# A decoder block on one core: queries first from x by channels, delta-rule queries later, attention logits in three passes

## The chip, the core and the metric

The kernel runs on one core of a Trainium2 chip. A core has TensorE (matrix products and transposes, into PSUM), VectorE, ScalarE and GpSimd for the rest, and SyncE, which here only issues loads; each has its own queue of instructions, worked off in the order of the program, and they wait for each other by semaphores. SBUF is the memory on the chip, 128 partitions wide. The profile writes PE, DVE, ACT, POOL and SP for the five. The metric is the time of one execution on the device in microseconds (us), lower is better. The inputs lie in device memory at the start and the output is there at the end; what the host does to lay out inputs beforehand isn't in the time.

## The reference

One block of a decoder on 256 tokens of 1024 channels, all in float32. With `rmsnorm(x, w) = x * rsqrt(mean(x^2) + 1e-6) * w`:

```
h    = rmsnorm(x, norm1_w)
proj = h @ w_in
(gq, gk, gv, gz, ga, gb, nq, nkv, ngate, mgate) = split(proj)
y_a  = gated_deltanet(gq, gk, gv, gz, ga, gb, ...)
y_b  = native_sparse_attention(nq, nkv, ngate, ...)
gate_a, gate_b = split(sigmoid(mgate))
x = x + (gate_a * (y_a @ w_proj_a) + gate_b * (y_b @ w_proj_b)) @ w_out
h2 = rmsnorm(x, norm2_w)
x = x + (silu(h2 @ w_gate) * (h2 @ w_up)) @ w_down
```

The gated delta rule has 8 heads of 128: gq, gk and gv (1024 columns each) go through a causal convolution of four taps and silu, q and k are normed to length 1 (`x * rsqrt(sum(x^2) + 1e-6)`), then a triangular system is solved for each block of tokens. The sparse attention has 8 query heads of 128 in 2 groups: `q = rmsnorm(nq, q_norm_w)`, so a factor on all of h for one token changes q only through the 1e-6; keys and values are used in three ways, compressed (a two-layer perceptron on blocks of 32 tokens, with 8 MB of first-layer weights), selected, and in a window. The logits of the last two are `q @ k` of 128 queries by up to 256 keys, twice for each head and each half of the tokens: 16 units.

## The kernel before

**Weights as chunks.** Some 99 MB of traffic are mostly weights. They are worked off as 1 MB chunks in the order of `weight_chunks` (L52): gk, gq, gv (four chunks each, 0 to 11), kc and vc (columns for the compression), then the compression's `cmpk` chunks between `nq` chunks, then sv, wv, cmpv, gz (the z gate), and after them the merge, the output and the channel mixer. A chunk is loaded by SyncE into one of three buffers `raw[0..2]` (some nq chunks into `raw_ahead`), and, but for cmpk and cmpv, split in two: `w_hi` is the value rounded to the faster matmul format f32r (ScalarE, `split_hi`, L668) and `w_lo` what is left (VectorE, `split_lo`, L1058; its operands are `raw` and `w_hi`). There are two buffers for each half of a split (`w_hi` and `w_lo` 0 and 1), so a split waits until TensorE has done the chunk before the last. `three` (L1593) makes a product in three passes, hi by hi, hi by lo, lo by hi. A full chunk is 48 matmuls of 128x256 or 24 of 128x512, in two halves; `stream_ps` has two banks.

**The order is written out by hand.** TensorE, ScalarE, VectorE and GpSimd each have a loop over slots n (chunk numbers) and, within one, over two halves. In each slot stand the splits for the next chunk, the copies of the last chunk out of PSUM, and single steps that tables put there: `STAGE_AT` says at which half the delta rule's stages kt, vt, gram, kq, X4 ... o1 start, `SOLVES` where VectorE solves the diagonal blocks, `MISC_SLOTS` where small products of the attention stand (W2_V is the second layer for the values, ALL_OC the compressed attention's output), `TURN_Q` the turning of the queries (eight transposes each). What is late in one engine's queue makes everything behind it late.

**The start.** SyncE loads x by tokens (`x_sb`, two tiles of 512 KB), then the identity matrix, chunk 0 in three parts and chunks 1 and 2 in halves. VectorE and ScalarE make the mean squares and factors of the rows, VectorE `xn_sb`; TensorE, after constant matmuls (`keep_busy`, L1612), transposes it, and h by channels (`h_hi` and `h_lo`) is made out of PSUM. GpSimd issues the loads of the small vectors as rows (`rows_a`, `rows_b`), TensorE turns them after chunk 0, and VectorE copies them to `cols_a` (taps of the convolution) and `cols_b` (norm weights and the position term of the compression).

**The convolutions.** For a gk, gq or gv chunk ScalarE copies the product to `cin` and, with the last tap, to `cacc`; VectorE adds the other taps (`conv`, six operations, L1181); ScalarE makes silu (`conv_step`, L844) into kT, qT or vT; for kT and qT GpSimd squares it (`csq`, L575) and TensorE sums over the channels (`head_sums`, L1790, in slots 6 and 10). An nq chunk needs only eight squares with sums and two copies, on ScalarE. The stage kq is qT by kT, with VectorE taking it out under the mask ET (L1216).

**The logits.** `unit(i)` (L1941) makes, for one head and one half of the tokens, the logits of selected and window keys (`ksT`, `kwT`, L1950) with plain 32-bit matmuls, and the three engines do the softmax and the values around it, 16 units over the slots from gz2 on.

## Time and profile before

| | us |
|---|---|
| median of three runs (lowest, highest) | 559.23 (557.43, 561.15) |
| profiled execution, as a whole | 559.03 |
| its span, first to last instruction | 557.2 |
| TensorE busy in the span | 547.5 (98%) |
| VectorE busy | 396.8 (71%) |
| ScalarE busy | 305.0 (55%) |
| GpSimd busy | 69.7 (13%) |
| DMA traffic | 98.97 MB, mean 178 GB/s |

The rows further down are lines of that one profiled execution, so sums are made against its 559.03 us, of which 1.8 us lie around the span. "Idle before, releaser" says how long the engine stood still ahead of the instruction and whose end ended it. The ends of matmuls are modelled and overlap the next start, so steps of TensorE are best read from start to start; at the granted clock of 1.00 TensorE runs at 2.4 GHz. The chain that ended last is TensorE for 85% of the span and VectorE for 10%.

### The profile page before, as it was taken

The page shows a single profiled execution, that of the slowest core. Times are in us where ns is not written, and L with a number is a line of the kernel's source. Part 1 is how long each engine was busy: PE and PEld are TensorE (multiplying, and loading weights), DVE is VectorE, ACT ScalarE, POOL GpSimd, SP SyncE. Part 2 cuts the span into 40 slices and gives each one's busy share as a digit, 9 for nine tenths or more (in the row PEclk, how much of TensorE's full clock was granted, in tenths as well). Part 3 has the DMA queues.
Part 4 walks back from the last instruction along what each step waited for, and adds up shares of the span by engine and source line. Part 5 has one row for each costly group of instructions (what it writes and reads, how often), then busy time and mean ns, then how long its engine had stood idle before and what let it go on. Part 6 is the DMA issues. An engine that isn't in the chain of part 4 may idle for free.

```text
span 557.2 us, 9253 instructions
## 1 busy us (share of the span) xinstructions
PE 547.5 (98%) x3583; PEld 472.6 (85%) x3583; DVE 396.8 (71%) x649; ACT 305.0 (55%) x528; POOL 69.7 (13%) x107
## 2 busy tenths in 40 slices
PE   8999999999999999999999999999999999999996
PEld 8999999877777897788888888988888888888884
DVE  6879879976578737998886557567665766665763
ACT  6767669436445646656565343655545454545450
POOL 4221211683410000052000000000000000000000
PEclk9999999999999999999999999999999999999999
DMA  9945766455995352253544465755665766665622
GB/s 302 257 150 165 248 197 227 154 188 177 254 273 183 122 195 75 87 179 115 154 149 150 162 213 163 200 171 152 184 193 173 205 182 196 190 188 170 208 76 76
DMA packets 95467, 98.97 MB, mean 178 GB/s; under 512 B 5125, under 2 KB 75688, under 8 KB 95296
## 3 DMA queue, kind: packets, MB, share of 16 engines
q1 hardware_dynamic: 93168, 94.68, 55.1%
q0 software_dynamic: 1968, 2.64, 2.4%
q10 hardware_dynamic: 288, 1.05, 0.6%
q8 instruction: 29, 0.48, 0.4%
q14 instruction: 14, 0.11, 0.1%
HBM read 96.67 MB, written 1.84 MB: 177 GB/s over the span
## 4 chain that ended last, share of the span: by engine, by line
PE 85%; DVE 10%; ACT 2%; issue 2%; DMA 1%; DVEq 0%; ACTq 0%
PE ps L1596 17%; PE ps L1598 17%; PE ps L1597 17%; PE ps L1710 14%; PE ps L1713 7%; PE ps L1815 4%; DVE w_lo L1058 3%; PE ps L1601 3%; PE ps L1685 1%; PE ps L1975 1%; ACT w_hi L668 1%; DVE sc L1387 1%; DVE s_nm L1388 1%; PE ps L1950 1%; PE ps L1832 1%
## 5 line engine op out<-in xcount | busy, mean ns | idle before, releaser
L1058 DVE TENSOR_TENSOR w_lo<-raw,w_hi 128x2048 fp32r<-128x2048 f32 x74 | 170.6, 2306 | 99.0 <-ACT w_hi L668 98.9
L668 ACT ACTIVATE w_hi<-raw 128x2048 fp32r<-128x2048 f32 x74 | 141.5, 1913 | 73.5 <-PE ps L1598 64.9
L1710 PE MATMUL ps<-h_both,w_hi 128*128 128x512 f32 x352 | 122.7, 397 | 0.3 <-issue 0.2
L1713 PE MATMUL ps<-h_both,w_lo 128*128 128x256 f32 x352 | 91.2, 280 | 0.3 <-DVE h_both L1084 0.3
L1710 PEld LDWEIGHTS ps<-h_both,w_hi 128*128 128x128 f32 x352 | 63.8, 188 | 14.1 <-issue 1.5
L1713 PEld LDWEIGHTS ps<-h_both,w_lo 128*128 128x128 f32 x352 | 66.4, 189 | 4.0 <-issue 0.6
L1596 PE MATMUL ps<-w_hi,h_both 128*128 128x512 f32 x160 | 65.3, 408 | 0.1
L1598 PE MATMUL ps<-w_hi,h_both 128*128 128x512 f32 x160 | 62.6, 391 | 0.0
L1597 PE MATMUL ps<-w_lo,h_both 128*128 128x512 f32 x160 | 62.5, 391 | 0.0
L1596 PE MATMUL ps<-h_both,w_hi 128*128 128x256 f32 x208 | 59.5, 286 | 0.0
L1598 PE MATMUL ps<-h_both,w_lo 128*128 128x256 f32 x208 | 58.8, 283 | 0.0
L1597 PE MATMUL ps<-h_both,w_hi 128*128 128x256 f32 x208 | 58.8, 283 | 0.0
L1596 PEld LDWEIGHTS ps<-h_both,w_hi 128*128 128x128 f32 x208 | 39.9, 192 | 1.7 <-issue 1.7
L1597 PEld LDWEIGHTS ps<-h_both,w_hi 128*128 128x128 f32 x208 | 39.9, 192 | 0.0
L1598 PEld LDWEIGHTS ps<-h_both,w_lo 128*128 128x128 f32 x208 | 39.9, 192 | 0.0
L1596 PEld LDWEIGHTS ps<-w_hi,h_both 128*128 128x128 f32 x160 | 30.1, 188 | 8.2 <-issue 2.1
L1598 PEld LDWEIGHTS ps<-w_hi,h_both 128*128 128x128 f32 x160 | 30.0, 188 | 6.7
L1181 DVE SCALAR_TENSOR_TENSOR cacc<-cin,cols_a,cacc 128x256 f32<-128x256 f32 x72 | 35.0, 553 | 0.0
L1597 PEld LDWEIGHTS ps<-w_lo,h_both 128*128 128x128 f32 x160 | 30.1, 188 | 5.4
L1596 PE MATMUL ps<-w_hi,g_hi 128*128 128x512 f32 x88 | 34.4, 390 | 0.0
L1598 PE MATMUL ps<-w_hi,g_lo 128*128 128x512 f32 x88 | 34.3, 390 | 0.0
L1597 PE MATMUL ps<-w_lo,g_hi 128*128 128x512 f32 x88 | 34.3, 389 | 0.0
(383 smaller groups left out, 950.2 us busy)
## 6 DMA issues: line engine op xcount, KB each, us to landing
raw<-in_w_in SPq DMA_DIRECT2D x29, 1024.0 KB, 5.2
raw<-in_w_gate SPq DMA_DIRECT2D x22, 512.0 KB, 4.0
raw<-in_w_up SPq DMA_DIRECT2D x22, 512.0 KB, 5.3
raw<-in_w_down SPq DMA_DIRECT2D x11, 1024.0 KB, 4.9
raw<-in_cmp_w SPq DMA_DIRECT2D x8, 1024.0 KB, 6.6
raw<-in_w_proj_a SPq DMA_DIRECT2D x4, 1024.0 KB, 5.1
raw<-in_w_proj_b SPq DMA_DIRECT2D x4, 1024.0 KB, 5.0
raw<-in_w_out SPq DMA_DIRECT2D x4, 1024.0 KB, 5.1
```

Source lines behind the costliest of these rows:

```text
L668: nc.scalar.activation(w_hi[s % NSPL][:], raw[RAW_OF[n]][:], ACT.Copy).then_inc(hi_done, 1)
L1058: nc.vector.tensor_tensor(w_lo[s % NSPL][:], raw[RAW_OF[n]][:], w_hi[s % NSPL][:].bitcast(f32), ALU.subtract).then_inc(lo_done, 1)
L1181: ins = nc.vector.scalar_tensor_tensor(acc, src[:, a, j:j + SEQ], tap(k, a, j), acc, ALU.mult, ALU.add)
L1387: link(nc.vector.scalar_tensor_tensor(s, lg, col["rn"][:, h, t:t + 1], bg, ALU.mult, ALU.add))
L1388: nc.vector.tensor_reduce(scol["nm"][:, 2 * (i % 3):2 * (i % 3) + 2], s, AX.X, ALU.max, negate=True).then_inc(s_done, 1)
L1596: pe.matmul(bank, lhs(lh), rhs(rh), start=start, stop=False)
L1597: pe.matmul(bank, lhs(lh), rhs(rl), start=False, stop=False)
L1598: return pe.matmul(bank, lhs(ll), rhs(rh), start=False, stop=stop)
L1601: return pe.transpose(o, i, ident[0:n, 0:n])
L1710: cross = lambda stop: pe.matmul(banks[part][:], hi[:, k, part * P:(part + 1) * P], h_both[:, :, k, :], start=(k == 0), stop=stop)
L1713: end = pe.matmul(banks[part][:, 0:SEQ], lo[:, k, part * P:(part + 1) * P], h_hi[:, k, :], start=False, stop=False)
L1815: mm = lambda q, lhsT, rhs, start=True, stop=True: pe.matmul(b4[:, q, :], lhsT, rhs, start=start, stop=stop)
```

## The change

Four parts.

1. *Queries of the attention first.* The four nq chunks come first, gk, gv after them. The host hands x in transposed (`x_t`), and SyncE loads it by channels (`x_ch`) in three parts between the four tiles of chunk 0. ScalarE makes `xw_hi`, VectorE `xw_lo` of x times norm1_w; the nq chunks use these. The row factor is made meanwhile: GpSimd squares x and folds it (`xsq`), TensorE sums it (`input_sums`, after the first half of chunk 1), VectorE makes the factor (`input_factor`), TensorE spreads it to rows (`input_rows`), ScalarE copies those, VectorE multiplies (`xn_ch`), ScalarE and VectorE make h_hi and h_lo, for which chunk gk0 waits. The 1e-6 of the query's norm is corrected in VectorE's rsqrt of `rn`, which stands at (wv1, 0) and no longer at (cmpv1, 0). The small vectors come as columns from the host, by two GpSimd DMAs behind the squares and one of ScalarE.
2. *Delta-rule queries between the compression chunks.* gq0 to gq3 stand where nq0 to nq3 stood; their convolutions, silu, squares (`csq_q`, on GpSimd behind its DMAs of Db and DTb), sums (slot sv1) and rsqrt follow there, and stage kq goes from (cmpk1, 1) to (sv1, 1).
3. *Logits in three passes.* `unit` uses `three` with `q_hi`, `q_lo`, `k_hi` and `k_lo`, both kinds of keys in one instruction (`keysT`). The operands are made in the slot gz1 (`logit_operands`).
4. Counts of semaphores and places in SBUF follow.

Its core as a diff:

```diff
-    out = [("gk", i) for i in range(4)] + [("gq", i) for i in range(4)] + [("gv", i) for i in range(4)]
-    out += [("kc", 0), ("vc", 0), ("cmpk", 0), ("cmpk", 1), ("nq", 0), ("nq", 1), ("cmpk", 2), ("nq", 2), ("nq", 3), ("cmpk", 3)]
+    out = [("nq", i) for i in range(4)] + [("gk", i) for i in range(4)] + [("gv", i) for i in range(4)]
...
-AHEAD = (AT["nq", 0], AT["nq", 2])
+AHEAD = (AT["gq", 0], AT["gq", 2])
...
-STAGE_AT = {("vc", 0, 0): "kt", ("vc", 0, 1): "vt", ("cmpk", 0, 1): "gram", ("cmpk", 1, 1): "kq",
+STAGE_AT = {("vc", 0, 0): "kt", ("vc", 0, 1): "vt", ("cmpk", 0, 1): "gram", ("sv", 1, 1): "kq",
...
-SOLVES = {(AT["nq", 1], 1): 0, (AT["nq", 2], 0): 1}
+SOLVES = {(AT["gq", 1], 1): 0, (AT["gq", 2], 0): 1}
+SUMS_K, SUMS_Q = AT["gv", 2], AT["sv", 1]
+SILU_AT = {n + 2 - (n + 1 == FIRST_STAGE_SLOT): k for k, n in enumerate(CONVS)}
...
+            load_x(0, slice(0, 2))
+            load_tile(0)
+            load_tile(1)
+            load_x(1, slice(2, 4))
+            load_tile(2)
+            load_tile(3)
+            load_x(2, slice(4, KT))
...
+            for part in range(2):
+                k0 = part * KT // 2
+                if part == 0:
+                    pool.wait_ge(x_part[0], 16)
+                    pool.wait_ge(x_part[1], 16)
+                else:
+                    pool.wait_ge(x_part[2], 16)
+                link(nc.gpsimd.tensor_tensor(xsq[:, k0:k0 + 4, :], x_ch[:, k0:k0 + 4, :], x_ch[:, k0:k0 + 4, :], ALU.mult))
+                link(nc.gpsimd.tensor_tensor(xsq[:, k0:k0 + 2, :], xsq[:, k0:k0 + 2, :], xsq[:, k0 + 2:k0 + 4, :], ALU.add))
+                nc.gpsimd.tensor_tensor(xsq[:, k0, :], xsq[:, k0, :], xsq[:, k0 + 1, :], ALU.add).then_inc(squares_done, 1)
+            pool.wait_ge(squares_done, 2)
+            pool.dma_start(cols_b[:, ROW_N2:], vector_cols[:, ROW_N2:]).then_inc(cols_in, 16)
+            pool.dma_start(cols_a[:], conv_cols).then_inc(cols_in, 16)
...
+            squares(qT, csq_q, 8)
...
             for k in range(KT):
+                act.wait_ge(x_part[min(k // 2, 2)], 16)
+                nc.scalar.activation(xw_hi[:, k, :], x_ch[:, k, :], ACT.Copy, scale=cols_b[:, ROW_N1 + k:ROW_N1 + k + 1]).then_inc(xw_hi_done, 1)
+                if k < KT // 2:
+                    act.wait_ge(raw_tile[k], 16)
+                    nc.scalar.activation(w_hi[0][:, 2 * k:2 * k + 2, :], raw[0][:, 2 * k:2 * k + 2, :],
...
+            def logit_operands():
+                act.wait_ge(g_mm, stage_use("v1", NB - 1) + 1)
+                act.wait_ge(m_out, TURN_KW + 1)
+                nc.scalar.activation(k_hi[:], keysT[:], ACT.Copy).then_inc(k_hi_done, 1)
+                act.wait_ge(nq_out, 4)
+                for p in range(2):
+                    nc.scalar.activation(q_hi[:, 4 * p:4 * p + 4, :], nqT[:, 4 * p:4 * p + 4, :], ACT.Copy).then_inc(q_hi_done, 1)
...
+            for k in range(KT):
+                dve.wait_ge(xw_hi_done, k + 1)
+                nc.vector.scalar_tensor_tensor(xw_lo[:, k, :], x_ch[:, k, :], cols_b[:, ROW_N1 + k:ROW_N1 + k + 1], xw_hi[:, k, :].bitcast(f32),
+                                               ALU.mult, ALU.subtract).then_inc(xw_lo_done, 1)
+                if k < KT // 2:
+                    dve.wait_ge(*((first_hi, k + 1) if k < KT // 2 - 1 else (hi_done, 1)))
+                    nc.vector.tensor_tensor(w_lo[0][:, 2 * k:2 * k + 2, :], raw[0][:, 2 * k:2 * k + 2, :], w_hi[0][:, 2 * k:2 * k + 2, :].bitcast(f32),
+                                            ALU.subtract).then_inc(first_lo, 1)
             split_lo_halves(1)
-            dve.wait_ge(pre_pe, 3)
+
+            def input_factor():
+                dve.wait_ge(in_sums, 1)
+                link(nc.vector.tensor_scalar(xv[:, 0], ps[7][:, 0:TT], 1.0 / D_MODEL, EPS, ALU.mult, ALU.add))
+                link(nc.vector.tensor_scalar(xv[:, 1], xv[:, 0], RSQ_C, None, ALU.mult))
+                rsqrt(xv[:, 2], xv[:, 1], xv[:, 3], in_rstd)
+
+            def scale_input():
+                dve.wait_ge(in_rows_out, 1)
+                for k in range(KT):
+                    nc.vector.scalar_tensor_tensor(xn_ch[:, k, :], x_ch[:, k, :], cols_b[:, ROW_N1 + k:ROW_N1 + k + 1], in_rows[:],
+                                                   ALU.mult, ALU.mult).then_inc(xn_done, 1)
+
+            def input_low():
+                for p in range(2):
+                    dve.wait_ge(h_hi_done, 4 * p + 4)
+                    nc.vector.tensor_tensor(h_lo[:, 4 * p:4 * p + 4, :], xn_ch[:, 4 * p:4 * p + 4, :], h_hi[:, 4 * p:4 * p + 4, :].bitcast(f32),
+                                            ALU.subtract).then_inc(h_lo_done, 4)
+
+            dve.wait_ge(cols_in, 32)
             link(nc.vector.tensor_scalar(wk[:], cols_b[:, ROW_KN:ROW_KN + 3], cols_b[:, ROW_QN:ROW_QN + 1], DH ** -0.5, ALU.mult, ALU.mult))
             link(nc.vector.tensor_scalar(zw[:], cols_b[:, ROW_GDN:ROW_GDN + 1], 0.5, None, ALU.mult))
...
+            def logit_operands():
+                dve.wait_ge(k_hi_done, 1)
+                dve.wait_ge(m_out, TURN_KW + 1)
+                nc.vector.tensor_tensor(k_lo[:], keysT[:], k_hi[:].bitcast(f32), ALU.subtract).then_inc(k_lo_done, 1)
+                dve.wait_ge(m_pe, LOGITS_C + 1)
+                dve.wait_ge(nq_out, 4)
+                for p in range(2):
+                    dve.wait_ge(q_hi_done, p + 1)
+                    nc.vector.tensor_tensor(q_lo[:, 4 * p:4 * p + 4, :], nqT[:, 4 * p:4 * p + 4, :], q_hi[:, 4 * p:4 * p + 4, :].bitcast(f32),
+                                            ALU.subtract).then_inc(q_lo_done, 1)
+
...
+            def input_sums():
+                pe.wait_ge(squares_done, 2)
+                for t in range(TT):
+                    for part in range(2):
+                        last = pe.matmul(ps[7][:, t:t + 1], xsq[:, part * KT // 2, t * P:(t + 1) * P], ones[:, 0:1], start=(part == 0), stop=(part == 1))
+                last.then_inc(in_sums, 1)
...
+                        pe.wait_ge(k_lo_done, 1)
+                    if h % 4 == 0 and t == 0:
+                        pe.wait_ge(q_lo_done, h // 4 + 1)
+                    three(((q_hi, q_lo), (k_hi, k_lo)), log_ps[:].rearrange("p (a c) -> p a c", a=2)[:, :, 0:w],
+                          lambda q: q[:, h, t * P:(t + 1) * P], lambda k: k[:, h // 4, :, 0:w], True, True).then_inc(l_mm, 1)
```

**What moves in VectorE's queue, first slots.** The rows are instructions in the order of the queue, with line, operation, output and inputs, shape and the semaphores waited for; `w_lo_55` is the low half for chunk 1, `w_lo_54` that for chunk 2. Before, from the low half of chunk 1 on:

```order
L1046 TENSOR_TENSOR w_lo_55<-raw_50,w_hi_53 128x1024 [waits early_hi]
L1046 TENSOR_TENSOR w_lo_55<-raw_50,w_hi_53 128x1024 [waits hi_done]
L1131 COPY cols_b<-ps 128x77 [waits pre_pe]
L1132 COPY cols_a<-ps 128x96 [waits dve_step]
L1133 TENSOR_SCALAR wk<-cols_b 128x3
L1134 TENSOR_SCALAR zw<-cols_b 128x1 [waits dve_step]
L1046 TENSOR_TENSOR w_lo_54<-raw_51,w_hi_52 128x1024 [waits early_hi,dve_step]
L1046 TENSOR_TENSOR w_lo_54<-raw_51,w_hi_52 128x1024 [waits hi_done]
```

In the changed kernel:

```order
L1135 SCALAR_TENSOR_TENSOR xw_lo<-x_ch,cols_b,xw_hi 128x256 [waits xw_hi_done] x4
L1088 TENSOR_TENSOR w_lo_55<-raw_50,w_hi_53 128x1024 [waits early_hi]
L1088 TENSOR_TENSOR w_lo_55<-raw_50,w_hi_53 128x1024 [waits hi_done]
L1162 TENSOR_SCALAR wk<-cols_b 128x3 [waits cols_in]
L1163 TENSOR_SCALAR zw<-cols_b 128x1 [waits dve_step]
L1088 TENSOR_TENSOR w_lo_54<-raw_51,w_hi_52 128x1024 [waits early_hi,dve_step]
L1088 TENSOR_TENSOR w_lo_54<-raw_51,w_hi_52 128x1024 [waits hi_done]
L1145 TENSOR_SCALAR xv<-ps 128x2 [waits in_sums]
```

Ahead of the low halves of chunk 1 stand four pieces of xw_lo, and `wk`, still ahead of the low halves of chunk 2, now waits for the two loads of columns (`cols_in`) where before it followed two copies from PSUM; `xv`, the row factor, comes behind them.

**What moves in VectorE's queue between the compression chunks.** `w_lo_55<-raw_49` is the low half of nq3 before and of gq3 now, `w_lo_54<-raw_51` that of sv0; the rows of `sub_x` are the second solve. Before:

```order
L1290 TENSOR_REDUCE sub_t<-sub_x 128x4x4
L1058 TENSOR_TENSOR w_lo_55<-raw_49,w_hi_53 128x2048 [waits hi_done,raw_in0,dve_step]
L1286 TENSOR_TENSOR sub_x<-sub_m,sub_t 128x512
L1290 TENSOR_REDUCE sub_t<-sub_x 128x8x8 [waits dve_step]
L1286 TENSOR_TENSOR sub_x<-sub_t 128x512 [waits dve_step]
L1290 TENSOR_REDUCE sub_t<-sub_x 128x8x8 [waits dve_step]
L1298 COPY sub_tt<-sub_t 128x256 [waits solved]
L1058 TENSOR_TENSOR w_lo_54<-raw_51,w_hi_52 128x2048 [waits hi_done,raw_in2]
L1058 TENSOR_TENSOR w_lo_55<-raw_49,w_hi_53 128x2048 [waits hi_done,raw_in0]
```

In the changed kernel:

```order
L1100 TENSOR_TENSOR w_lo_55<-raw_49,w_hi_53 128x2048 [waits hi_done,raw_in0]
L1314 TENSOR_TENSOR sub_x<-sub_m,sub_t 128x512
L1318 TENSOR_REDUCE sub_t<-sub_x 128x8x8 [waits dve_step]
L1314 TENSOR_TENSOR sub_x<-sub_t 128x512 [waits dve_step]
L1318 TENSOR_REDUCE sub_t<-sub_x 128x8x8 [waits dve_step]
L1326 COPY sub_tt<-sub_t 128x256 [waits solved]
L1100 TENSOR_TENSOR w_lo_54<-raw_51,w_hi_52 128x2048 [waits hi_done,raw_in2]
L1209 SCALAR_TENSOR_TENSOR cacc_150<-cin_130,cols_a,cacc_150 128x256 [waits copied]
L1209 SCALAR_TENSOR_TENSOR cacc_150<-cin_130,cols_a,cacc_150 128x256
L1209 SCALAR_TENSOR_TENSOR cacc_150<-cin_130,cols_a,cacc_150 128x256 [waits dve_step] x4
L1209 SCALAR_TENSOR_TENSOR cacc_151<-cin_131,cols_a,cacc_151 128x256 [waits copied]
```

Between the low halves of sv0 and sv1 stand two convolutions (each begins with a row that waits for `copied`). Those of gq0 and gq1 stand likewise ahead of and behind the first solve.

**What moves in the queues of ScalarE and VectorE around gz1.** ScalarE before, from the last rows of stage v1 on (`kwT` are the window keys, `gate_t` the tanh of a half of gz1, `kn` a stage's output):

```order
L878 ACTIVATE Db<-ps,cols 128x128 [waits act_step] x2
L893 ACTIVATE kwT<-ps,wk 128x2x2x128 [waits m_pe]
L800 ACTIVATE gate_t<-ps 128x512 [waits half_done]
L886 ACTIVATE kn<-kT 128x512 [waits g_out1]
L886 ACTIVATE kn<-kT 128x512 [waits g_out2]
```

ScalarE in the changed kernel:

```order
L902 ACTIVATE Db<-ps,cols 128x128 [waits act_step] x2
L917 ACTIVATE keysT<-ps,wk 128x2x2x128 [waits m_pe]
L949 ACTIVATE k_hi<-keysT 128x1024 [waits m_out,g_mm]
L952 ACTIVATE q_hi<-nqT 128x1024 [waits nq_out]
L952 ACTIVATE q_hi<-nqT 128x1024
L823 ACTIVATE gate_t<-ps 128x512 [waits half_done]
L910 ACTIVATE kn<-kT 128x512 [waits g_out1]
```

Three roundings of 128x1024 stand ahead of `gate_t`. VectorE before, from the end of stage o1 on (`zs` is the z gate times its sigmoid part, read out of the bank of a gz half):

```order
L1233 SCALAR_TENSOR_TENSOR kT<-ps,cols,Db 128x128
L1320 SCALAR_TENSOR_TENSOR hid<-hid,ps 128x64 [waits hid_th]
L1321 TENSOR_SCALAR hid<-hid 128x64 [waits dve_step]
L1442 SCALAR_TENSOR_TENSOR zs<-gate_u,ps 128x512 [waits zt]
L1058 TENSOR_TENSOR w_lo_55<-raw_50,w_hi_53 128x2048 [waits hi_done,raw_in1]
```

VectorE in the changed kernel:

```order
L1261 SCALAR_TENSOR_TENSOR kT<-ps,cols,Db 128x128
L1348 SCALAR_TENSOR_TENSOR hid<-hid,ps 128x64 [waits hid_th]
L1349 TENSOR_SCALAR hid<-hid 128x64 [waits dve_step]
L1381 TENSOR_TENSOR k_lo<-keysT,k_hi 128x1024 [waits m_out,k_hi_done]
L1386 TENSOR_TENSOR q_lo<-nqT,q_hi 128x1024 [waits q_hi_done,nq_out,m_pe]
L1386 TENSOR_TENSOR q_lo<-nqT,q_hi 128x1024 [waits q_hi_done]
L1481 SCALAR_TENSOR_TENSOR zs<-gate_u,ps 128x512 [waits zt]
L1100 TENSOR_TENSOR w_lo_55<-raw_50,w_hi_53 128x2048 [waits hi_done,raw_in1]
```

Three subtractions of 128x1024 stand between `hid` and `zs`, and ahead of the low half of the next chunk.

## Rows read from the trace of the kernel before

**Rows 1.** The page, busy us and costliest groups (busy, mean ns | idle before, releaser).
```profile
PE 547.5 (98%) x3583; PEld 472.6 (85%) x3583; DVE 396.8 (71%) x649; ACT 305.0 (55%) x528; POOL 69.7 (13%) x107
...
L668 ACT ACTIVATE w_hi<-raw 128x2048 fp32r<-128x2048 f32 x74 | 141.5, 1913 | 73.5 <-PE ps L1598 64.9
```

**Rows 2.** Timeline of TensorE, first 36 us: start, us, engine, line, operation.
```profile
1.03 4.86 PE L1614 MATMUL ps<-ones_sq 128*128 128x128 f32 x28 [1.03 <-POOL ones_sq L552]
...
9.82 0.78 PE L1754 MATMUL ps<-h_both,w_hi 128*128 128x256 f32 x4
...
15.83 0.36 PE L1596 MATMUL ps<-h_both,w_hi 128*128 128x256 f32 x1
...
36.06 0.32 PE L1601 MATMUL ps<-ident,small_ch 40*128 40x40 f32 x2
```

**Rows 3.** Timeline of VectorE, first 36 us.
```profile
17.32 2.36 DVE L1046 TENSOR_TENSOR w_lo<-raw,w_hi 128x1024 fp32r<-128x1024 f32 x2
19.60 2.46 DVE L1181 SCALAR_TENSOR_TENSOR cacc<-cin,cols_a,cacc 128x256 f32<-128x256 f32 x6
...
26.14 3.25 DVE L1181 SCALAR_TENSOR_TENSOR cacc<-cin,cols_a,cacc 128x256 f32<-128x256 f32 x6
```

**Rows 4.** Timeline of GpSimd, first 36 us.
```profile
11.81 2.41 POOL L564 TENSOR_TENSOR w_lo<-raw,w_hi 128x1024 fp32r<-128x1024 f32 x1 [1.51 <-ACT w_hi L690]
...
27.07 1.24 POOL L575 TENSOR_TENSOR csq<-kT 128x512 f32<-128x512 f32 x1 [10.70 <-ACT kT L847]
```

**Rows 5.** DMA issues: what, queue, count, KB each, median us to landing.
```profile
levels<-in_c_levels POOLq DMA_DIRECT2D x1, 48.0 KB, 5.7
```

**Rows 6.** Stretches: us, busy us per engine (x instructions), granted clock, DMA share, GB/s.
```profile
2.00:10.00 8.00, 7.35 (x50) 6.47 (x49) 4.73 (x16) 4.87 (x13) 3.08 (x6) 1.00 1.02 355
...
117.90:137.00 19.10, 19.10 (x109) 14.82 (x112) 13.49 (x23) 11.88 (x35) 10.70 (x35) 1.00 0.61 198
```

**Rows 7.** Timeline of all engines, 242 to 248 us.
```profile
244.23 3.38 DVE L1058 TENSOR_TENSOR w_lo<-raw,w_hi 128x2048 fp32r<-128x2048 f32 x1
...
245.43 3.09 POOL L630 TENSOR_TENSOR kT<-kT,cols 128x512 f32<-128x512 f32 x1
```

**Rows 8.** Timeline of VectorE, 116 to 160 us.
```profile
122.52 0.27 DVE L1270 MEMSET sub_t<- 128x256 f32 x1
...
127.15 2.29 DVE L1058 TENSOR_TENSOR w_lo<-raw,w_hi 128x2048 fp32r<-128x2048 f32 x1 [1.36 <-ACT w_hi L668]
129.36 1.06 DVE L1286 TENSOR_TENSOR sub_x<-sub_m,sub_t 128x512 f32<-128x512 f32 x1
...
133.31 2.29 DVE L1058 TENSOR_TENSOR w_lo<-raw,w_hi 128x2048 fp32r<-128x2048 f32 x1
140.16 2.29 DVE L1058 TENSOR_TENSOR w_lo<-raw,w_hi 128x2048 fp32r<-128x2048 f32 x1 [4.56 <-ACT w_hi L668]
```

**Rows 9.** Timeline of ScalarE, two places.
```profile
139.93 0.41 ACT L1006 ACTIVATE hid_tok<-ps 128x256 f32<-128x256 f32 x1
...
206.34 0.60 ACT L800 ACTIVATE gate_t<-ps 128x512 f32<-128x512 f32 x1
```

**Rows 10.** Timeline of GpSimd, 126 to 152 us.
```profile
144.55 0.56 POOL L619 DMA_DIRECT2D DTb<-sub_dt  x1
```

**Rows 11.** Timeline of TensorE, four places.
```profile
76.53 1.06 PE L1798 MATMUL ps<-csq,ones_sq 128*32 128x512 f32 x8
...
108.81 3.39 PE L1815 MATMUL ps<-qT,kT 128*128 128x128 f32 x28
...
140.42 1.03 PE L1601 MATMUL ps<-ident,nq_tok 128*128 128x128 f32 x8
...
207.46 2.02 PE L1815 MATMUL ps<-AXb,ET 128*128 128x128 f32 x16
```

**Rows 12.** Timeline of TensorE, the last unit's logits.
```profile
284.34 0.59 PE L1950 MATMUL ps<-ksT,nqT 128*128 128x256 f32 x2
...
285.20 0.60 PE L1601 MATMUL ps<-ident,sc 128*128 128x128 f32 x4
```

## What the change does to the time: the prediction

> **What bounds the kernel now.** I read the busy times first: TensorE is busy for 547.5 of the 557.2 us of the span [rows 1], so all its idle time is under 10 us. Two things follow. Work taken off VectorE or ScalarE gives nothing by itself; and each wait that the change puts in front of TensorE counts in full. The timelines say where the others stand. At the start TensorE fills time with matmuls on constants and does its first useful one at 9.82 us [rows 2]. Later, VectorE is idle for 1.36 and 4.56 us before two of its weight splits, because ScalarE's high half comes late [rows 8]. That slack decides what moved work costs, and it isn't even: between 117.9 and 137.0 us VectorE has 13.49 us of work in 19.10 [rows 6].
>
> **The start.** Chunk 0 no longer waits for the norm. x and the tiles of chunk 0 now come in turn, x complete after 2 MB; at the 355 GB/s of 2 to 10 us [rows 6] its first half is there at about 5.5 us, the rest at 8.6. The 14 constant matmuls (28 records) end at 5.9 [rows 2], and useful ones can follow at once: up to 9.8 - 5.9 = 3.9 us won. Against it:
>
> *The squares.* GpSimd now squares and folds x: twice a multiply of 128x1024, an add of 128x512 and one of 128x256. Its subtraction of 128x1024 took 2.41 us and its 128x512 square 1.24 [rows 4], so a set is 2.4 + 1.2 + 0.6 = 4.2 at most; the adds may be cheaper, and I take 3.7, 7.4 for both. VectorE meanwhile makes xw_lo and w_lo, all with two operands in SBUF. A row of before shows what such a pair does: a split of weights that takes 2.29 us alone took 3.38 us, and GpSimd's 128x512 product beside it 3.09 instead of some 1.24 [rows 4, 7, 8]: one stands while the other works. So the 7.4 us and VectorE's work for chunk 0 (four quarter splits, 2.8; four of xw_lo at 2.46 / 6 = 0.41 [rows 3]) take turns from 5.5 us on. The last piece of chunk 0 is then ready at about 15.5 and TensorE through at 16.1, where 5.9 + 5.5 = 11.4 would do without the squares. The Trainium skill, "SBUF — State Buffer", section "SBUF: two separate sides", has the shared port pair as an exclusive lock for a whole instruction, between a VectorE operation with two SBUF inputs and GpSimd. By it the collision is certain; without it the sum would be the one of (E) below. The row agrees.
>
> *The columns.* VectorE's row of wk waits for two GpSimd DMAs that are issued behind all the squares (15.8 us), the second 0.55 us after the first, with 5.7 us to landing for a load of this shape [rows 5, 10]: 22.1 us. Behind it in VectorE's queue stand both halves of w_lo for chunk 2 (2.36 [rows 3]) and the operations of the factor. So TensorE has chunk 1 from 18.6 (four more xw_lo and two halves come first) to 24.5, and chunk 2 from 24.9 (22.1 + 0.4 + 2.36). Chunk 2 ends at 30.8, a turn of nq (8 transposes, 0.9) follows, chunk 3 runs to 37.3. The factor (27.0), in_rows, eight products and the halves of h lie beside it, and gk0 starts at 37.5. Before, the three chunks after the first and the small columns took 36.06 - 15.83 = 20.23 us, 3 x 5.8 and 2.8, and so four chunks without the small columns were done at 33.25 [rows 2]: +4.25. Further on the queries' sums of squares leave this part (1.0, and 0.4 for four transposes [rows 11]), and one turn of nq (0.9 [rows 11]) comes in. **Start: +3.8 us.** The 3.9 won are spent, and as much again.
>
> **The middle.** gq0 to gq3 with their convolutions (six operations, 2.46 us alone, 3.25 beside a GpSimd square [rows 3]) now lie between the compression chunks, where nq0 to nq3 had none. I replay it on the clock of before. gq0 begins where kq stood, at 108.8 [rows 11], and ends at 114.6; gq1 to 120.4, cmpk2 1.0, gq2 to 127.2. ScalarE has gq0's copies (1.4, by gate_t's 0.60 for 128x512 [rows 9]) and w_hi of gq2 (1.9 [rows 1]) done at 117.9. From there VectorE's queue is one chain: w_lo 2.3, conv 2.46, first solve 3.3 (122.52 to 125.8), conv 2.46, w_lo of gq3 2.3 [rows 8]: 130.7. TensorE, through at 127.2, waits 3.5 us. Then the second solve 4.0 (129.36 to 133.31), w_lo of sv0 2.3, two convs 4.9: 142.0. ScalarE's silu of gq3 stands ahead of hid_tok, which comes at 143.0 (142.0, silu 0.6, hid_tok 0.4 [rows 9]); TensorE, through gq3 (136.5), cmpk3 and half of sv0, wants it at 140.3: 2.7 us. GpSimd's squares of the queries stand behind its 16 DMA issues, the last of which ends at 145.1 [rows 10]; with the solve 1 us later they start at 146.1, four of 1.24: 151.0. TensorE's sums want them at 149.2: 1.8 us. That is 8.0 of waits; two turns of nq leave (1.8), the sums (1.4) come. **Middle: +7.6 us** (+9.4 with the slower convolutions). The rsqrt of rn, ten small operations of 0.2, stands a slot later, ahead of a w_lo: **+0.5**, two or three of them.
>
> **The logits.** A unit of 256 keys spent 285.20 - 284.34 = 0.86 us on its four 32-bit instructions [rows 12], one of 128 keys half of that. As three passes in the faster format they cost what weight chunks do (5.8 / 24 = 0.24 for 512 columns): three of 0.23 to 0.24 make 0.69, and 0.36 for the short ones. Sixteen units: 8 x 0.17 + 8 x 0.07 = 1.9 us; VectorE sets the end of some, so I keep **-1.2 us**. For it ScalarE makes k_hi and q_hi, three copies of 128x1024 (1.0 each, half a w_hi [rows 1]), ahead of gate_t. Before, gate_t was done at 206.94 [rows 9], and zs and the eight operations that free o1's banks followed. With gate_t done at 209.85 and zs at 210.5, o1, done on TensorE at 209.2 before [rows 11], waits for a bank and ends at 211.5: +2.3. VectorE then has k_lo and q_lo (three of 1.18 [rows 3]) ahead of the next zs: 217.5, zs to 218.2. TensorE, with gz2's first half (2.9) and W2_V (0.6) done at 215.0, waits 3.2 for that bank; the next half runs beside nothing that gives it back. With -0.15 for the shorter first unit: **+5.35 us**.
>
> **Sum.** 3.8 + 7.6 + 0.5 + 5.35 - 1.2 = +16.05 us on the profiled execution of 559.03 (span 557.2 and 1.8 around it): 575.1; the median of the runs is 559.23, the same to 0.2. **Forecast 575 us.**
>
> **Rivals.** (A) *The other side: only the start counts.* VectorE and ScalarE keep up: 559.0 - 3.9 + 1.3 (sums and rows on TensorE) - 1.9 = 554.5. For it: 5.6 us of VectorE's 19.10 are free [rows 6], and most late work has cover. Against: the chain from 117.9 to 142.0 is 24.1 us long, and TensorE has but 19.1 of work to 137.0; it decides if that chain fitted into those. (B) *Half of it hides*: the middle or the end of gz costs nothing, because waits that I have in a row fall together: 575 - 7.6 = 567, or 570. (C) *Both hide*: 562, within 1%. (D) *The clock.* TensorE's granted clock is 1.00 in each stretch of before that I read [rows 6]; with waits of 2.7 to 3.5 us in front of it the clock could fall to 1.2 GHz. A half chunk of 2.9 us then takes 5.8, for one or two halves: +3 to +6, 579. The Trainium skill, "TensorE: Matmul & The Clock Gate", Part 1, has an idle engine fall back to 1.2 GHz; no row here shows it. (E) *No collision at the start*: chunk 0 ends at 11.4, but chunk 2 still waits for the columns, at about 20 to 21; 2 to 3 us less: 572, inside the forecast.
>
> **How the numbers follow.** Forecast with (E) 0.50, from 570 to 580; B 0.18, C 0.12, A 0.10, D 0.10. Slower by over 1% (5.6 us, about what a measurement of this kernel can tell from no change): forecast, B and D, 0.78. Faster by over 1%: the better half of A, 0.06. Within: C and the rest of A, 0.16. The range of 8 in 10 leaves out A and part of C: 562 to 583; the top is D, or convolutions of 3.25 (+1.8) and squares of 4.2.
>
> **What would show it.** Right: the first useful matmul near 5.9; VectorE waiting for cols_in for several us ahead of chunk 2's w_lo; xw_lo well over 0.41 us beside GpSimd; gaps of TensorE before gq3, before the product of hid_tok, before the sums for q, inside o1 and before gz2's second half. Wrong: gk0 starting by 33 us; VectorE idle between 118 and 142; gz2 running through. My weakest steps are the share of the squares in chunk 0's delay, and that the three waits of the middle add up.

## The result and the profile after

The changed kernel takes 580.82 us, median of four runs (579.77 to 582.00); the kernel before, timed with it, 559.31 (557.43 to 561.15). The ratio is 1.0389, with a 95% interval of 1.0363 to 1.0414: slower by 3.9%, or 21.5 us, where I forecast 575 and a range to 583. The profiled execution of after took 580.22 us, its span 578.2, which is 21.0 more than before.

Read from the starts of the same matmuls in both traces, the 21.0 us came in these places:

| up to | before | after | added here | forecast |
|---|---|---|---|---|
| cmpk0 starts | 102.34 | 109.87 | +7.5 | +3.8 |
| the products of stage X4 are through | 154.25 | 171.93 | +10.15 | +7.6 |
| the second half of gz1 starts | 204.60 | 222.29 | 0.0 | +0.5 |
| ALL_OC starts | 215.67 | 238.74 | +5.4 | +5.35 |
| the last matmul starts | 551.76 | 574.28 | -0.55 | -1.2 |
| the span ends | 557.2 | 578.2 | -1.5 | 0 |

The last row isn't the change's. The two profiled executions differ in how long the last stores took to be issued and done, as these two lines of SyncE's queue show (the first is of before, the second of after). From the last matmul to the end of the span it is 5.44 us in this execution of before, 3.92 in after, and 3.7 in e12 below, which is the kernel before but for its logits.

```profile
550.93 4.18 SPq L546 DMA_DIRECT2D out<-out_sb  x5
```

```profile
573.45 2.68 SPq L567 DMA_DIRECT2D out<-out_sb  x5
```

The page of after, busy times and TensorE's granted clock in 40 slices:

```profile
PE 552.6 (96%) x3554; PEld 474.9 (82%) x3554; DVE 411.8 (71%) x669; ACT 308.8 (53%) x527; POOL 71.7 (12%) x108
...
PEclk8899999997999999999999999999999999999999
```

TensorE now has 25.6 us of its span idle, where it was 9.7 [rows 1]; and though it does hardly more work, it is busy for 5.1 us longer, mostly because it ran part of it at a lower clock. The timeline of TensorE in after (start, us, what, and in brackets the idle time before it and whose end ended it), cut to the places that the prediction spoke of:

```profile
5.87 0.71 PE L1708 MATMUL ps<-w_hi,xw_hi 128*128 128x512 f32 x2
...
11.21 1.05 PE L1711 MATMUL ps<-w_lo,xw_hi 128*128 128x512 f32 x2 [1.89 <-DVE w_lo L1139]
...
18.64 0.77 PE L1647 MATMUL ps<-w_hi,xw_hi 128*128 128x512 f32 x1 [2.87 <-DVE w_lo L1088]
```

```profile
138.46 0.55 PE L1647 MATMUL ps<-h_both,w_hi 128*128 128x256 f32 x1 [3.40 <-issue]
...
151.97 0.63 PE L2048 MATMUL ps<-sel,hid_tok 128*128 128x32 f32 x4 [0.91 <-ACT hid_tok L1046]
158.76 1.07 PE L1841 MATMUL ps<-csq_q,ones_sq 128*32 128x512 f32 x8 [0.60 <-POOL csq_q L605]
167.75 1.16 PE L1856 MATMUL ps<-qT,kT 128*128 128x128 f32 x8 [0.68 <-DVE ET L1244]
```

```profile
228.96 0.71 PE L1856 MATMUL ps<-AXb,ET 128*128 128x128 f32 x4 [2.32 <-DVE kT L1261]
...
235.77 0.50 PE L1647 MATMUL ps<-w_hi,h_both 128*128 128x512 f32 x1 [1.20 <-DVE zs L1481]
```

Each gap that was forecast is there, in the forecast's order. The useful work starts at 5.87 (forecast 5.9; before 9.82 [rows 2]). "issue" at 138.46 says that the profile saw no releaser: it is the chunk gq3 waiting for its low half.

Stretches of after: start:end, their length, busy us of TensorE, its weight loads, VectorE, ScalarE and GpSimd (x instructions), granted clock, DMA share, GB/s.

```profile
10.00:16.00 6.00, 4.15 (x10) 2.52 (x10) 6.00 (x5) 3.58 (x7) 5.76 (x5) 0.72 0.83 278
16.00:22.00 6.00, 3.35 (x9) 2.70 (x10) 4.37 (x8) 1.88 (x2) 3.78 (x7) 0.72 0.91 213
...
229.00:234.00 5.00, 5.00 (x20) 3.77 (x24) 4.15 (x11) 4.53 (x7) 0.00 (x0) 0.66 0.00 0
240.00:570.00 330.00, 326.61 (x1745) 278.06 (x1745) 229.99 (x312) 173.37 (x283) 12.16 (x8) 1.00 0.54 166
```

```profile
138.00:144.00 6.00, 5.54 (x26) 5.57 (x27) 5.86 (x7) 1.83 (x2) 1.11 (x2) 0.50 0.64 208
```

From 138 to 144 us TensorE was granted 0.50, its lower level of 1.2 GHz, after it had stood still for 3.4 us; between 10 and 16, 16 and 22 and 229 and 234 the clock was at 0.50 for a part of the time, behind the standstills of 1.89, 2.87 and 2.32 us. Before, once TensorE had begun, its longest wait was 0.58 us, and the mean granted clock of the execution was 1.00.

### The profile page after: what moved, and what is told of

It reads as the page before. It is cut to its first block, busy times and chain, and to the rows that moved or that the text cites. A ratio compares the mean times of both kernels' runs of the same rounds, so it can differ in the third digit from the quotient of the medians.

```text
span 578.2 us, 9231 instructions
## 1 busy us (share of the span) xinstructions
PE 552.6 (96%) x3554; PEld 474.9 (82%) x3554; DVE 411.8 (71%) x669; ACT 308.8 (53%) x527; POOL 71.7 (12%) x108
## 4 chain that ended last, share of the span: by engine, by line
PE 76%; DVE 12%; ACT 5%; issue 3%; DMA 3%; SPq 0%; DVEq 0%; ACTq 0%
PE ps L1647 16%; PE ps L1649 15%; PE ps L1648 15%; PE ps L1778 14%; PE ps L1781 7%; DVE w_lo L1100 3%; PE ps L1856 3%; DMA raw<-in_w_in 3%; PE ps L1652 2%; ACT w_hi L701 2%; PE ps L1753 1%; PE ps L1875 1%; DVE xw_lo L1135 1%; DVE sc L1426 1%; DVE s_nm L1427 1%
## 5 line engine op out<-in xcount | busy, mean ns | idle before, releaser
L1781 PE MATMUL ps<-h_both,w_lo 128*128 128x256 f32 x352 | 91.3, 280 | 0.3 <-DVE h_both L1126 0.3
L1778 PEld LDWEIGHTS ps<-h_both,w_hi 128*128 128x128 f32 x352 | 63.9, 188 | 13.8 <-issue 1.7
L1647 PE MATMUL ps<-h_both,w_hi 128*128 128x256 f32 x224 | 65.5, 292 | 4.5 <-issue 3.4
L1781 PEld LDWEIGHTS ps<-h_both,w_lo 128*128 128x128 f32 x352 | 66.4, 189 | 4.0 <-issue 0.6
L1648 PE MATMUL ps<-h_both,w_hi 128*128 128x256 f32 x224 | 64.5, 288 | 0.0
L1649 PE MATMUL ps<-h_both,w_lo 128*128 128x256 f32 x224 | 64.5, 288 | 0.0
L1647 PE MATMUL ps<-w_hi,h_both 128*128 128x512 f32 x128 | 52.8, 412 | 2.1 <-DVE zs L1481 1.4
L1649 PE MATMUL ps<-w_hi,h_both 128*128 128x512 f32 x128 | 50.8, 397 | 0.0
L1648 PE MATMUL ps<-w_lo,h_both 128*128 128x512 f32 x128 | 50.6, 395 | 0.0
L1647 PEld LDWEIGHTS ps<-h_both,w_hi 128*128 128x128 f32 x224 | 44.2, 198 | 6.9 <-issue 6.9
L1648 PEld LDWEIGHTS ps<-h_both,w_hi 128*128 128x128 f32 x224 | 44.3, 198 | 0.0
L1649 PEld LDWEIGHTS ps<-h_both,w_lo 128*128 128x128 f32 x224 | 44.2, 197 | 0.0
L1209 DVE SCALAR_TENSOR_TENSOR cacc<-cin,cols_a,cacc 128x256 f32<-128x256 f32 x72 | 31.9, 510 | 1.8 <-ACT cacc L785 1.7
L1647 PEld LDWEIGHTS ps<-w_hi,h_both 128*128 128x128 f32 x128 | 24.5, 191 | 8.9 <-issue 2.3
L760 ACT ACTIVATE usum<-ps 128x256 f32<-128x256 f32 x22 | 8.4, 384 | 43.6 <-PE ps L1778 43.6
L965 ACT ACTIVATE sc<-sc,s_nm 128x128 f32<-128x128 f32 (+1 forms) x32 | 14.3, 449 | 28.2 <-DVE s_nm L1427 28.1
```

Source lines behind the costliest of these rows:

```text
L760: nc.scalar.activation(part[i % 2][:], gu_banks(i)[half][:, SEQ:], ACT.Copy).then_inc(copied_one, 1)
L965: nc.scalar.activation(sc[i % 3][:, a, 0:w], sc[i % 3][:, a, 0:w], ACT.Exp, bias=scol["nm"][:, 2 * (i % 3) + a:2 * (i % 3) + a + 1], accum ...
L1209: ins = nc.vector.scalar_tensor_tensor(acc, src[:, a, j:j + SEQ], tap(k, a, j), acc, ALU.mult, ALU.add)
L1647: pe.matmul(bank, lhs(lh), rhs(rh), start=start, stop=False)
L1648: pe.matmul(bank, lhs(lh), rhs(rl), start=False, stop=False)
L1649: return pe.matmul(bank, lhs(ll), rhs(rh), start=False, stop=stop)
```

## Experiments

Twelve kernels. Those whose names begin with e1 to e11 are the changed kernel with an edit, e12 is the kernel before with part 3 of the change. Ratios are to the kernel before, timed on the same chip, three rounds (e12 five); the changed kernel itself is not among them, its 1.0389 is of the first measurement, where before took 559.31 us and not 557.3 to 557.4, so I compare places in the traces first and ratios second. The nearest yardstick among the ratios is e1, which moved nothing that counts: 1.0413. All compute the whole result; e8 to e11 have matmuls on constants more.

### The start: e1, e2, e9

**e1** issues the two loads of columns ahead of the squares.

```diff
+            pool.dma_start(cols_b[:, ROW_N2:], vector_cols[:, ROW_N2:]).then_inc(cols_in, 16)
+            pool.dma_start(cols_a[:], conv_cols).then_inc(cols_in, 16)
             for part in range(2):
...
             pool.wait_ge(squares_done, 2)
-            pool.dma_start(cols_b[:, ROW_N2:], vector_cols[:, ROW_N2:]).then_inc(cols_in, 16)
-            pool.dma_start(cols_a[:], conv_cols).then_inc(cols_in, 16)
```

> The two GpSimd loads of columns are issued ahead of the squares of x instead of behind them; nothing else changes. Theory A (the step of the prediction: chunk 2 starts when cols_in lets VectorE past wk): VectorE's wait of 1.56 us ahead of wk goes, its low halves of chunk 2 are ready 2 us earlier, and TensorE's gk0 starts about 2 us before 41.1: 578.8 us. Theory B (the trace of the changed kernel: the low halves of chunk 2 are done at 24.05, while TensorE is busy with chunk 1 until 26.5, so nobody waits for them): the wait goes, gk0 still starts at 41.1 within 0.5 us, 580.8. I hold B.

Measured: 580.06 us, ratio 1.0413 (1.0377 to 1.0449). VectorE no longer waits for the columns, yet gk0 starts at 41.73 us, where the changed kernel has 41.13. That is no loss either: in the seven kernels below that have the changed kernel's start, gk0 starts between 40.74 and 42.25. The columns held nobody, as theory B has it. In the changed kernel VectorE did wait for them and had both low halves of chunk 2 at 24.05, but TensorE was busy with chunk 1 until 26.5.

**e2** moves the squares to ScalarE, unfolded, so that the sums take 16 one-column matmuls in place of 4.

```diff
-                link(nc.gpsimd.tensor_tensor(xsq[:, k0:k0 + 4, :], x_ch[:, k0:k0 + 4, :], x_ch[:, k0:k0 + 4, :], ALU.mult))
...
                     split_hi_halves(1)
+                    for part in range(2):
+                        nc.scalar.activation(xsq[:, 4 * part:4 * part + 4, :], x_ch[:, 4 * part:4 * part + 4, :], ACT.Square).then_inc(squares_done, 1)
...
-                    for part in range(2):
+                    for k in range(KT):
```

> The squares of x are made on ScalarE, two of 128x1024 (about 1.05 us each) behind its high halves of chunk 1, and not on GpSimd; TensorE sums all eight squared tiles itself (16 small matmuls instead of 8, +0.8 us). Theory A (GpSimd and VectorE lock each other out): xw_lo and the low parts of chunk 0 take 0.48 and 0.69 us each again, chunk 1 starts at about 13.6 instead of 18.6 us, TensorE's clock doesn't fall there, and gk0 starts 5 us earlier: 575.5. Theory B (the operations of VectorE were late for other reasons: loads, ScalarE): gk0 starts within 1 us of 41.1, 581.

Measured: 581.64 us, ratio 1.0434 (1.0404 to 1.0464). What GpSimd's squares do to VectorE is plain in the changed kernel's timelines. VectorE:

```profile
5.55 0.48 DVE L1135 SCALAR_TENSOR_TENSOR xw_lo<-x_ch,cols_b,xw_hi 128x256 fp32r<-128x256 f32 x1
6.76 0.69 DVE L1139 TENSOR_TENSOR w_lo<-raw,w_hi 128x512 fp32r<-128x512 f32 x1 [0.73 <-ACT w_hi L712]
7.37 2.12 DVE L1135 SCALAR_TENSOR_TENSOR xw_lo<-x_ch,cols_b,xw_hi 128x256 fp32r<-128x256 f32 x1
...
11.96 2.38 DVE L1139 TENSOR_TENSOR w_lo<-raw,w_hi 128x512 fp32r<-128x512 f32 x1
```

GpSimd:

```profile
6.90 2.31 POOL L591 TENSOR_TENSOR xsq<-x_ch 128x1024 f32<-128x1024 f32 x1 [4.95 <-DMA x_ch<-in_x_t]
```

The same operation of VectorE takes 0.48 us before 6.90 and 2.12 behind it, the quarter split 0.69 and 2.38: it waits out GpSimd's whole instruction. In e2 both stay short and chunk 0 is through at 12.0, where the changed kernel needs 15.8. But the gain is gone before gk0, which starts at 44.02. TensorE of e2:

```profile
15.52 0.64 PE L1638 MATMUL ps<-w_hi,xw_hi 128*128 128x512 f32 x1 [3.53 <-DVE w_lo L1079]
...
19.93 4.49 PE L1665 MATMUL ps<-ones,xsq 128*128 128x1 f32 x32
```

It stands still for 3.53 us before chunk 1, does it at the lower clock until 19, and the 16 one-column matmuls (32 records) take 4.36 us to the next start, against 0.80 for 4 of them in the changed kernel; my expectation had priced the difference at 0.8. (For the last part of them the clock was at 0.50 again.) Two things at once, then, and neither number of the expectation. That the two engines collide is shown, what it costs in the end isn't.

**e9** mends what e2 broke: the squares on ScalarE, folded on VectorE as they were on GpSimd, the sums half a chunk later, and nine constant matmuls ahead of chunk 1.

```diff
+            def input_folds():
+                dve.wait_ge(squares_done, 2)
+                link(nc.vector.tensor_tensor(xsq[:, 0:4, :], xsq[:, 0:4, :], xsq[:, 4:8, :], ALU.add))
+                nc.vector.tensor_tensor(xsq[:, 0:2, :], xsq[:, 0:2, :], xsq[:, 2:4, :], ALU.add).then_inc(squares_done, 1)
...
                 if n == 1:
+                    input_folds()
                     input_factor()
...
-                    if (n, half) == (1, 0):
+                    if (n, half) == (1, 1):
                         input_sums()
```

> The start again, without the two things that spoiled the run with squares on ScalarE: the folding of the squares is two additions of VectorE (2 us) behind the low halves of chunk 2, so TensorE has 4 small matmuls as in the changed kernel and not 16 (those took 4.4 us); they stand behind chunk 1. The loads of columns stay behind the squares. And TensorE does 9 matmuls on constants (1.9 us) ahead of chunk 1, where it stood still for 3.5 us before its clock fell. Theory A (the start is lost to the collision of GpSimd with VectorE and, behind it, to the clock that falls): chunk 1 starts by 15, the granted clock stays at 1.00 to 40 us, gk0 starts at 36 instead of 41.1, ratio 1.030 (the changed kernel has 1.039). Theory B (the start is bound by the loads and the chain of the norm): gk0 at 40 or later, ratio 1.037 or more.

Measured: 583.96 us, ratio 1.0469 (1.0448 to 1.0490), the slowest of all. VectorE and then TensorE of e9:

```profile
20.76 0.23 DVE L1159 TENSOR_SCALAR wk<-cols_b 128x3 f32<-128x3 f32 x1 [5.95 <-DMA cols_a<-in_conv_cols]
...
21.21 2.36 DVE L1080 TENSOR_TENSOR w_lo<-raw,w_hi 128x1024 fp32r<-128x1024 f32 x2
23.49 1.22 DVE L1137 TENSOR_TENSOR xsq<-xsq 128x1024 f32<-128x1024 f32 x1
```

```profile
25.48 1.87 PE L1672 MATMUL ps<-ones,xsq 128*128 128x1 f32 x8 [5.99 <-DVE xsq L1138]
```

The first half worked: without the collision, and at a clock of 1.00, chunk 1 is through at 19.5 and not at 26.5. Some 6 us were there to be had (0.8 of the 7.0 are the row sums, which stand further on in e9). Then the wait that e1 had found harmless is uncovered: VectorE stands 5.95 us for the columns, and my edit put the folds, and so TensorE's sums and chunk 2, in series behind it. TensorE stands for 5.99 us, its clock is at 0.51 from 23 to 33, and gk0 starts at 43.37. That is the number of theory B, but not its reason. Some 1.7 us more than in e1, e3 and e4 go by between the start of cmpk0 and stage X4 (60.58 against 58.67 to 58.95), where the clock is at 0.50 from 162 to 166 behind a wait of 2.12 us. So the prediction's step that the columns set the start of chunk 2 is false for the changed kernel and true as soon as chunk 1 is early. I didn't run e9 with e1's order of loads.

### The middle: e5, e6, e7, e8, e10

There are two chains here. Since the starts of these kernels differ by up to 1.1 us from the changed kernel's, I give the distance from the start of cmpk0 to the sums for q; it is 48.89 us in the changed kernel, and 48.86 to 49.22 in e1, e2, e3, e4 and e9, which have the same middle. VectorE's (splits, convolutions, solves) sets gq3 and hid_tok. The other goes from the second solve through GpSimd's DMAs and the squares to TensorE's sums for q.

**e5** puts the low half of gq3 ahead of gq1's convolution on VectorE.

```diff
-                if n - 1 in CONVS and n != FIRST_STAGE_SLOT:
+                if n - 1 in CONVS and n not in (FIRST_STAGE_SLOT, AT["cmpk", 2]):
                     conv(CONVS.index(n - 1))
+                if n == AT["gq", 2]:
+                    conv(CONVS.index(AT["gq", 1]))
```

> VectorE makes the low half of gq3 ahead of the convolution of gq1 instead of behind it. In the trace of the changed kernel TensorE waits 3.4 us there and then runs at half its clock for six us (3 us lost). Theory A (each of these waits counts in full, as I added them up): the wait shrinks to 1.1 us and the clock holds, 580.8 - 5.3 = 575.5. Theory B (the second solve, 16 DMA issues of GpSimd and its four squares of the queries, which end at 158.66, are a chain of their own that TensorE meets at the sums): the first gap closes, TensorE waits longer before the sums for q, which still start at 158.8, and the time is 580.8 within 0.7. I hold B.

Measured: 580.40 us, ratio 1.0421 (1.0396 to 1.0446). TensorE of e5:

```profile
135.76 0.36 PE L1649 MATMUL ps<-h_both,w_hi 128*128 128x256 f32 x1 [1.01 <-issue]
144.28 0.47 PE L1649 MATMUL ps<-w_hi,h_both 128*128 128x512 f32 x1 [1.53 <-issue]
149.92 0.63 PE L2050 MATMUL ps<-sel,hid_tok 128*128 128x32 f32 x4 [2.63 <-ACT hid_tok L1046]
158.10 1.07 PE L1843 MATMUL ps<-csq_q,ones_sq 128*32 128x512 f32 x8 [0.36 <-POOL csq_q L605]
```

The gap before gq3 shrinks from 3.40 to 1.01, cmpk3 starts at 141.68 instead of 147.04, and from cmpk0 to the sums it is 48.56 us, 0.3 less than in the changed kernel: the wait has moved, not gone, as theory B has it.

**e6** makes the squares of q on ScalarE, right behind each silu, and not on GpSimd behind its DMAs.

```diff
-            squares(qT, csq_q, 8)
+            pool.wait_ge(conv_done, 12)
...
+                    if k >= 8:
+                        act.wait_ge(conv_done, k + 1)
+                        act.wait_ge(conv_sq, 4)
+                        nc.scalar.activation(csq_q[k - 8][:].rearrange("p a (t c) -> p (a t) c", t=TT), dst, ACT.Square).then_inc(conv_sq, 1)
```

> The four squares of the delta-rule queries are made by ScalarE right behind each silu (0.6 us each), not by GpSimd behind its DMA issues. Theory B of the run before: GpSimd's chain is gone, but TensorE meets the sums at 158.1 anyway, only 0.6 us earlier, as hid_tok comes at 151.6 + 0.6 + 0.6 for the silu and square ahead of it; VectorE's flat operations, 6.4 us for four beside GpSimd's squares and 2.0 without, take 2.0 again, which helps nobody waited for: 580.2, between 579.5 and 581.5. Theory A (the waits add up): 580.8 - 0.6, the same. It is the half of a pair with the next run.

Measured: 579.14 us, ratio 1.0390 (1.0369 to 1.0411). The wait for the squares is gone, but hid_tok is waited for 1.91 us at 151.29 (0.91 in the changed kernel), and the distance is 49.56 us. Behind that wait the clock is at 0.50 again (0.57 from 151 to 155), and from the product of hid_tok to the sums it takes 7.74 us, where e1, without its wait for the squares, needs 6.18. Those 1.6 us at the lower clock are more than the whole loss of 0.7; without them e6 would have won some 0.9 (my estimate, 49.56 less 1.56 against 48.89). So e5 shows one chain hiding what the other gives; e6 shows it only in part.

**e7** is e5 and e6 together.

> The two edits together: the low half of gq3 first, and the queries' squares on ScalarE. If TensorE's time to the sums is the larger of two chains (theory B), neither edit alone gives more than 0.7 us but both do: the sums start at about 156.5 instead of 158.8, set by hid_tok behind the last two convolutions, and the time is 578.5. If the waits add up (theory A), it is the sum of the two: 575.

Measured: 581.19 us, ratio 1.0430 (1.0405 to 1.0456), and a distance of 51.51 us, longer than with either. TensorE of e7, then two of its stretches:

```profile
145.40 0.67 PE L1653 MATMUL ps<-w_hi,h_both 128*128 128x512 f32 x1 [2.14 <-issue]
152.31 1.06 PE L2054 MATMUL ps<-sel,hid_tok 128*128 128x32 f32 x4 [2.33 <-ACT hid_tok L1050]
```

```profile
145.00:149.00 4.00, 3.60 (x9) 2.86 (x10) 4.00 (x11) 1.26 (x3) 3.59 (x7) 0.57 1.03 364
152.00:160.00 8.00, 7.70 (x22) 6.29 (x23) 3.43 (x7) 1.73 (x3) 2.99 (x6) 0.57 0.64 174
```

Both chains are mended, and the time went to TensorE itself: two standstills of over 2 us, each with the clock at 0.50 for a time behind it (0.57 over each of the stretches). Neither theory had that.

**e8** fills the gap before gq3 of the changed kernel with 20 constant matmuls. This measures what the clock costs by itself.

```diff
                 for half in range(2):
+                    if (n, half) == (AT["gq", 3], 0):
+                        keep_busy(20, 7)
                     last = half_chunk(n, half)
```

> TensorE does 20 matmuls on constants (about 3 us) into an unused bank ahead of gq3, where it otherwise waits 3.4 us for VectorE. This measures what the fall of the clock costs. Theory A: the granted clock stays at 1.00 from 138 to 145, gq3 ends 3 us earlier, and all of it shows: 577.8. Theory B: the clock stays at 1.00 and gq3 ends 3 us earlier, but the sums for q still start at 158.8 behind GpSimd's squares: 580.8 within 0.7. I hold B.

Measured: 579.67 us, ratio 1.0401 (1.0373 to 1.0429). TensorE of e8, then the stretch from 132 to 164:

```profile
159.32 1.06 PE L1841 MATMUL ps<-csq_q,ones_sq 128*32 128x512 f32 x8 [1.82 <-POOL csq_q L605]
```

```profile
132.00:164.00 32.00, 29.20 (x207) 24.88 (x207) 30.23 (x50) 13.29 (x19) 19.45 (x43) 1.00 0.69 186
```

The clock stays at 1.00, and of the 3 us that it had cost (48 + 48 matmuls of gq2 and gq3 and the gap take 18.0 us from start to start in the changed kernel: 11.6 of work, 3.4 of waiting, 3.0 of slow clock) 0.6 are won: the distance is 48.32 us. TensorE, faster now, waits 1.82 us for the squares where it waited 0.60. Up to the sums, then, the slow clock of the changed kernel lay for the most part inside the time for which GpSimd's chain made TensorE wait anyway. e1, e3 and e4 say the same: their clock was low for 3 to 4 us there and not for 6, they wait 1.90 to 2.06 us for the squares, and the distance is the changed kernel's. Behind the sums it isn't all hidden: to the start of X4 e8 needs 58.74 us and e1, e3 and e4 58.67 to 58.95, the changed kernel 59.97, of which 0.68 is a wait for ET that the other four show shorter or not at all.

**e10** takes all of it: e5 and e6, the copy hid_tok ahead of ScalarE's splits, and 8 constant matmuls (16 records, 2.05 us) ahead of sv0, where e7 stood still first.

```diff
+                    if n - 1 == AT["cmpk", 3]:
+                        act.wait_ge(half_done, 2 * n)
+                        nc.scalar.activation(hid_tok[:], ps[6][:, 0:CW], ACT.Copy).then_inc(hid_raw, 1)
...
+                    keep_busy({(AT["sv", 0], 0): 8}.get((n, half), 0), 7)
                     last = half_chunk(n, half)
```

> The middle again: low half of gq3 first and the queries' squares on ScalarE, as in the run with both, and now ScalarE copies hid_tok ahead of the split of sv1 and the last silu, and TensorE does 8 matmuls on constants (1.7 us) ahead of sv0, where it stood still for 2.1 us. In the run with both, TensorE's clock was at half from 145.5 to 148.5 and from 152.5 to 159, and its sums for q came at 161.6. Theory A (it is the clock that ate the two edits: the waits alone are short): clock 1.00 from 130 to 160, sums at 157 (158.8 in the changed kernel), ratio 1.036. Theory B (the chain of VectorE alone sets the sums): sums at 158.5 or later, ratio 1.039.

Measured: 578.94 us, ratio 1.0375 (1.0359 to 1.0391). TensorE of e10, then 100 to 200 us:

```profile
137.05 0.35 PE L1656 MATMUL ps<-h_both,w_hi 128*128 128x256 f32 x1 [0.99 <-issue]
143.96 2.05 PE L1674 MATMUL ps<-ones_sq 128*128 128x128 f32 x16
...
157.27 1.07 PE L1850 MATMUL ps<-csq_q,ones_sq 128*32 128x512 f32 x8
```

```profile
100.00:200.00 100.00, 95.55 (x947) 80.59 (x946) 81.95 (x194) 49.74 (x79) 34.96 (x71) 1.00 0.66 199
```

From cmpk0 to the sums it is 46.41 us, 2.5 less than in the changed kernel. To the start of X4 it is 56.23: 3.7 us less than in the changed kernel's trace (59.97), but 2.4 to 2.7 less than in e1, e3 and e4, which have the same middle. So some 2.5 of the 10.15 us are won. Against e7, the early copy and 2.05 us of filler are worth 5.1 together; which of the two did it isn't shown. The ratio, 1.0375, is to be held against e1's 1.0413.

### The logits: e3, e4, e12

**e3** takes part 3 out of the changed kernel: no operands, the plain 32-bit logits.

```diff
-                    three(((q_hi, q_lo), (k_hi, k_lo)), log_ps[:].rearrange("p (a c) -> p a c", a=2)[:, :, 0:w],
-                          lambda q: q[:, h, t * P:(t + 1) * P], lambda k: k[:, h // 4, :, 0:w], True, True).then_inc(l_mm, 1)
+                    for a in range(2):
+                        last = pe.matmul(log_ps[:, a * SEQ:a * SEQ + w], nqT[:, h, t * P:(t + 1) * P], keysT[:, h // 4, a, 0:w], start=True, stop=True)
+                    last.then_inc(l_mm, 1)
```

> The third part is undone alone: the units' logits are four 32-bit matmuls again, and k_hi, q_hi, k_lo and q_lo are not made. Theory A (the trace: the operands cost 5.4 us around gz1 and gz2, the cheaper logits give back 2.1): the waits of TensorE before o1's last block (2.32) and before gz2's second half (1.20) and the half clock from 230 to 233 go, 580.8 - 5.4 + 2.1 = 577.5. Theory B (the gain of the cheaper logits is the larger): over 581. Theory C (the stall at o1 comes from the shifted stages and stays): 581 to 583.

Measured: 574.43 us, ratio 1.0305 (1.0277 to 1.0332). TensorE runs through o1 and gz2 without a gap, and ALL_OC starts at 232.63, 6.1 us earlier. From there to the last matmul it takes 335.57 us; the changed kernel takes 335.54. Part of the 6.1 came earlier: from the turn of the keys, just ahead of gz1's second half, to ALL_OC it is 11.42 us before, 16.81 in the changed kernel and 11.43 in e3. So the operands cost the whole of the 5.4, and the three passes gave back nothing that can be seen. Why not, is in the waits of TensorE from ALL_OC to 420 us (for whom, sum in us, times, longest). Before:

```profile
PE ps L1601 <- ACT pt L943: 0.6, 2, 0.4
PE ps L1950 <- DVE s_nm L1388: 0.4, 1, 0.4
```

After:

```profile
PE ps L1652 <- ACT pt L975: 1.1, 2, 0.7
PE ps L1647 <- DVE s_nm L1427: 0.7, 1, 0.7
PE ps L1652 <- DVE sc L1437: 0.6, 1, 0.6
```

The units' matmuls did get shorter as worked out: the three passes take 0.69 us from start to start, 0.36 with the half as many keys, or 1.9 us less over the 16 units. But TensorE now waits 2.4 us for the softmax of VectorE and ScalarE, where it waited 1.0, and 0.8 in e3. Of 1.9, 1.4 to 1.6 are gone that way.

**e4** spreads the operands: k_hi and half of q_hi behind gate_t on ScalarE, the other half in gz2; on VectorE behind zs and in gz3.

```diff
                     if half == 1 and n in MIX_TURNS:
                         split_mix(MIX_TURNS[n])
+                    if (n, half) == (AT["gz", 1], 1):
+                        logit_operands(0)
...
-                    if (n, half) == LOGIT_LOWS:
-                        logit_operands()
+                    if (n, half) == (AT["gz", 3], 0):
+                        logit_operands(1)
```

> The three-pass logits stay; only the places of their operands change. ScalarE makes gate_t first, then k_hi and the first half of q_hi, the second half in the slot of gz2; VectorE makes k_lo and the first half of q_lo behind zs of gz1 and ahead of the split of gz3, the second half in the slot of gz3. Theory A (it is the place in the queues that costs, not the work): gate_t is 3.1 us earlier, TensorE runs through o1 and gz2, 580.8 - 5.0 = 575.8. Theory B (VectorE has no room for three more operations anywhere here): what is won at o1 comes back before gz3 or unit 0, 579 or more.

Measured: 575.24 us, ratio 1.0318 (1.0295 to 1.0341). No gap at o1 or gz2, ALL_OC at 233.68; but then one line of TensorE:

```profile
243.34 0.39 PE L1651 MATMUL ps<-k_hi,q_hi 128*128 128x256 f32 x1 [1.81 <-DVE s_nm L1429]
```

and 337.2 us from ALL_OC to the last matmul, 1.65 more than e3 and after. Behind this wait the clock is at 0.50 from 244.4 to 248, which is part of those 1.65. From the turn of the keys to the last matmul it is 352.35 us in the changed kernel, 348.66 in e4 and 347.00 in e3: 3.7 of the 5.35 us were the place, and the new place has a price of its own, as VectorE's second low half now stands ahead of the first softmax.

**e12** puts part 3, laid out as in e4, on the kernel before. Five rounds.

```diff
-        ksT, kwT = own("ksT", [P, GROUPS, SEQ]), own("kwT", [P, GROUPS, SEQ])
+        keysT_at = take(4 * KB)
+        keysT, k_lo = at("keysT", keysT_at, [P, GROUPS, 2, SEQ]), at("k_lo", keysT_at, [P, GROUPS, 2, SEQ], f32r)
+        k_hi = ar(1, "k_hi", (P, GROUPS, 2, SEQ), f32r, off=2 * KB)
```

> The kernel before with the third part alone, its operands at the later places: ScalarE gate_t, then k_hi and half of q_hi; VectorE k_lo and half of q_lo behind zs of gz1; the other halves a slot later. Theory A (the logits are 2.1 us cheaper on TensorE and nothing else moves): gz1 and gz2 run through, the end is 1.5 to 2 us earlier, ratio 0.9970. Theory B (VectorE sets the end of the units, as it waits less than TensorE there): ratio 1.000. Theory C (the three operations still stand in front of something): over 1.002.

Measured: 559.40 us against 557.36, ratio 1.0025 (1.0014 to 1.0037). (The quotient of the two medians would be 1.0037; the means give 1.0024.) Up to ALL_OC nothing is late but for 0.4 us from the start of the kernel, and the same wait as in e4 follows, with the clock at 0.50 from 226.5 to 230 behind it:

```profile
225.78 0.39 PE L1628 MATMUL ps<-k_hi,q_hi 128*128 128x256 f32 x1 [1.81 <-DVE s_nm L1416]
```

From ALL_OC to the last matmul it is 1.1 us more than before. The logits in three passes, so placed, are a loss of a quarter of a per cent, and no gain, on a kernel that has none of the change's other waits. Theory A is out; a place for the operands without this wait I didn't try.

### All together: e11

**e11** is e9's start, e10's middle and e4's operands.

> The two runs before together, and the operands of the logits at their later places (which alone gave 1.032 against 1.039). If the three places are independent, the ratio is 1.0389 - 0.009 - 0.003 - 0.007 = 1.020, about 568.5 where before takes 557.4. If the later ones absorb the earlier (waits for loads or for VectorE in the place of those removed), 1.026 or more. Either way it stays slower than before, since the convolutions of gq between the compression chunks still cost VectorE 10 us there.

Measured: 574.82 us, ratio 1.0311 (1.0292 to 1.0329). gk0 starts at 43.59 (2.5 later than in the changed kernel), the sums at 158.81, ALL_OC at 232.51. The middle made up for the start, the operands brought their part, and 17.5 us of the loss remain: far from the 1.020 of three independent mends. No kernel of this study beats the one before.

## Why the prediction was right, and where its numbers failed

**Direction and mechanism.** Slower by over 1% had 0.78, and the forecast's own case came: TensorE, without slack, stands wherever the change puts VectorE's, ScalarE's or GpSimd's work in front of it. The rival that only the start counts, and those in which half or all of it hides, are out, and so is the one without a collision. The rival of the clock, given 0.10, came on top of the forecast and not in its place.

The size was a third more than I forecast, 21.0 us for 16.05, and near the top of the range. The difference of 4.95 is +3.7 at the start, +2.55 in the middle, -0.5 for rn, +0.65 for the logits and -1.5 for the last stores. The lower clock alone is 1.2 of it at the start and some 3 in the middle; I had it as a rival and at nothing in the sum.

**The start was twice as large: +7.5, not +3.8.** The first useful matmul (5.87, forecast 5.9), the collision of the squares with VectorE and the start of chunk 1 (18.64, forecast 18.6) were right. Two steps failed. TensorE was to have chunk 1 from 18.6 to 24.5: it ended at 26.5, 1.2 us of that because the clock was at 0.50 until past 21 us, after TensorE had stood for 2.87 us, and 0.8 for the row sums, for which 5.9 had next to no room. And the factor, in_rows, the products and the halves of h were to "lie beside it", with gk0 at 37.5: TensorE waits 0.84 for nq_tok and 1.06 for the low half of h, and gk0 starts at 41.13. That the columns set chunk 2 was also wrong, though harmless: they landed in time for it (e1). It was only waiting to become true (e9).

The Trainium skill, "SBUF — State Buffer", section "SBUF: two separate sides", speaks of a lock for the whole instruction between GpSimd and a VectorE operation with two SBUF inputs: the traces agree (0.48 and 2.12 us for the same operation, and 0.48 again in e2 without GpSimd's squares).

**The middle: +10.15, not +7.6.** Up to the sums for q the step held to 0.2 us: from cmpk0 to the sums I had 48.66 (151.0 less 102.34), and the trace has 48.89. It held although the waits in it are not the forecast's (3.40, 0.91 and 0.60, for 3.5, 2.7 and 1.8), because the end of GpSimd's chain, which the forecast had at 151.0 as well, sets the place of the sums. GpSimd, last DMA issue and squares:

```profile
153.87 0.56 POOL L651 DMA_DIRECT2D DTb<-sub_dt  x1
154.45 4.26 POOL L605 TENSOR_TENSOR csq_q<-qT 128x512 f32<-128x512 f32 x4
```

My weakest step was "that the three waits of the middle add up". They don't: they are pieces of one distance, and its length is the longer of two chains. e5, e6 and e8 take one piece away each, and the others grow (the distance moves by -0.3, +0.7 and -0.6, the +0.7 with the lower clock in it); most of the lower clock between 138 and 144 fitted into it too.

Behind the sums 13.2 us went by to the end of X4 where my sum leaves 10.85. Of these 2.3 us, 1.1 were in my own rows. Laid out with them, this stretch is 1.4 for the sums and their turn, 6.93 for what stood from 147.32 to 154.25 before, and 3.6 for kq, so 11.9, and the middle would have been +8.7. The short sum, 8.0 of waits less 1.8 and plus 1.4, had lost that. Another 0.9 is kq (0.68 of it the wait for ET: 4.60 us from start to start in after, 3.67 in e10).

Added up over the whole middle the trace has 5.6 us more of waits than before, where I had 8.0; some 3.1, what is left over, of lower clock and of starting again behind a wait, where I had none; and 1.4 more of TensorE's own work (read in e10, at a clock of 1.00 and without the filler), where I had 0.4 less. In that work the chunks are 35.4 us for 33.8: gq's matmuls of 128x256 take a little longer than nq's of 128x512. Waits priced too high and work priced too low made up for each other in part, which is luck.

**rn:** +0.5 forecast, 0.0 measured.

**The operands of the logits: +5.4, forecast +5.35.** The chain is there step by step. ScalarE:

```profile
224.23 1.06 ACT L949 ACTIVATE k_hi<-keysT 128x1024 fp32r<-128x1024 f32 x1
225.20 1.99 ACT L952 ACTIVATE q_hi<-nqT 128x1024 fp32r<-128x1024 f32 x2
227.09 0.58 ACT L823 ACTIVATE gate_t<-ps 128x512 f32<-128x512 f32 x1
```

VectorE:

```profile
231.63 1.22 DVE L1381 TENSOR_TENSOR k_lo<-keysT,k_hi 128x1024 fp32r<-128x1024 f32 x1
232.77 2.35 DVE L1386 TENSOR_TENSOR q_lo<-nqT,q_hi 128x1024 fp32r<-128x1024 f32 x2
235.04 0.68 DVE L1481 SCALAR_TENSOR_TENSOR zs<-gate_u,ps 128x512 f32<-128x512 f32 x1
```

o1 waits 2.32 us (forecast 2.3) and gz2 1.20 (forecast 3.2). The second wait is shorter because TensorE came to it late, having run at 0.66 from 229 to 234. That changed nothing in the sum, for VectorE's zs sets the end. In e1 the clock stayed at 1.00 in this place, and gz2 waits 2.81 us:

```profile
235.27 0.50 PE L1647 MATMUL ps<-w_hi,h_both 128*128 128x512 f32 x1 [2.81 <-DVE zs L1481]
```

```profile
226.00:240.00 14.00, 8.88 (x58) 6.11 (x57) 9.92 (x17) 7.23 (x15) 0.00 (x0) 1.00 0.09 23
```

From the turn of the keys to ALL_OC it is 16.82 us there, and 16.81 in the changed kernel.

**The logits: nothing, where I kept -1.2.** The step from 1.9 to 1.2, because "VectorE sets the end of some", had the right sign and was too small. Before to after it is -0.55 by the last matmul, from e3 to after it is -0.03, and e12 ends at +0.25%. What the shorter matmuls gave, TensorE's longer waits for the softmax took back.

**The clock.** The rival had it low "for one or two halves: +3 to +6". It fell four times, each time after TensorE had stood still (1.89, 2.87, 3.40 and 2.32 us), and came back in some 3 to 6 us. The Trainium skill, "TensorE: Matmul & The Clock Gate", Part 1, has an idle engine fall back to 1.2 GHz; the traces agree in kind, though not every wait of some 2 us was followed by a fall (see the last section). What it costs depends on what comes next: about 3 us of TensorE's time between 138 and 147, of which 0.6 shows at the sums (e8) and 1.2 at X4, since another chain was longer, and nothing around gz2; in e7, where that chain had been shortened, it ate all that was won and 2.6 us more.

## What to carry to other kernels

On a kernel whose TensorE is busy 98% of the time, work moved between two chunks is free only where the whole chain of the other engines, from its last meeting with TensorE to the next, is shorter than TensorE's own work in between; count the chain, not the gaps, and take the longest of the chains that meet. Before mending a wait, ask which other wait stands right behind it: five mends here (e1, e5, e6, e8, e9) removed what they aimed at and moved the time by less than a per cent, or the wrong way. And faster matmuls in a stage where VectorE and ScalarE are as late as TensorE bring little but the cost of their operands. Last, look at how far the same stretch differs between kernels that have it in common (1.5 us at gk0, 1.3 at X4 here) before a microsecond is read as a result.

## What the hardware showed that I had not expected

- In a kernel that is otherwise at 1.00, each standstill of TensorE of 2.87 us or more (up to 6.15, in e11) brought the granted clock down to 0.50, and there it stayed for another 2.5 to 7 us after work had begun again, though the engine was fully busy. With waits of 0.99, 0.96 and 0.76 us, as in e10, it stayed at 1.00. In between it went either way: the same wait of 1.81 us at the first softmax was followed by a fall in e4 and e12 and by none in e11; the waits of 2.3 and 2.8 us at o1 and gz2 by none in e1, e6, e9 and e10, while in after, e2, e7 and e8 the clock fell at o1. So a forecast can't take such a fall as certain or as excluded. And it also fell without a standstill: in e2 between 22 and 23 us, behind over 2 us of one-column matmuls in an unbroken row.
- One-column 32-bit matmuls are dear: 4 of them take 0.80 us, 16 take 4.36 (e2, the clock at 1.00 up to 22 us, at 0.50 from 23 on), which is 0.2 us and more for one, nearly as much as a matmul of 512 columns in the faster format (0.23).
- Four adds of 128x240 by VectorE take 2.02 us in the kernel before, 2.00 in e7, and 6.43 in the changed kernel, where they lie beside GpSimd's four squares of q (4.26 us). I had counted that collision at the start only.
